# One hybrid decoder layer on eight cores: key and value tiles cut to what each core's rows need

### What does this kernel compute?

```python
D_MODEL, SEQ, DEC_BATCH, DEC_SEQ, PAST_LEN, PAGE_SIZE = 2048, 512, 8, 4, 2048, 128
N_HEADS, HEAD_DIM, D_FF = 16, 64, 5632
...
def in_proj(x, norm_g, w_in, q_g, k_g):
    h = rms_norm(x, norm_g) @ w_in
    q, k, v, u, g_attn, g_pool = jnp.split(h, cuts, axis=-1)
    q = rms_norm(q.reshape(b, t, N_HEADS, HEAD_DIM), q_g)
    k = rms_norm(k.reshape(b, t, N_HEADS, HEAD_DIM), k_g)
...
def stick_breaking(q, k, v, sb_bias, q_pos, k_pos):
    z = jnp.einsum('bthd,bshd->bhts', q, k) * (HEAD_DIM ** -0.5)
    z = z + sb_bias[None, :, None, None]
    causal = k_pos[None, :] < q_pos[:, None]
    log_keep = jnp.where(causal, jax.nn.log_sigmoid(-z), 0.0)
    after = lax.cumsum(log_keep, axis=3, reverse=True) - log_keep
    a = jnp.exp(jnp.where(causal, jax.nn.log_sigmoid(z) + after, -jnp.inf))
    return jnp.einsum('bhts,bshd->bthd', a, v)
...
def merge_and_ffn(x, o_attn, o_pool, g_attn, g_pool, w_attn_proj, w_out, norm2_g, w_gate_up, w_down):
    a = o_attn.reshape(b, t, ATTN_WIDTH) @ w_attn_proj
    mixed = jax.nn.sigmoid(g_attn) * a + jax.nn.sigmoid(g_pool) * o_pool
    h = x + mixed @ w_out
    gate, up = jnp.split(rms_norm(h, norm2_g) @ w_gate_up, 2, axis=-1)
    return h + (jax.nn.silu(gate) * up) @ w_down
```

### What does the change do?

The 60-row program is made three times, with 4, 3 and 2 tiles of keys and values. A core takes the one that reaches back from its last row to token 0: parts 1 and 2 end at tokens 152 and 212 (2 tiles), parts 3 and 4 at 272 and 332 (3 tiles), parts 5 to 7 at 392, 452 and 512 (4 tiles). The input, mask, score width, key and value work and the turns of keys shrink with the tiles; buffers that others share room with keep their place through `SPACE`, which is 512 for all three. With fewer tiles than ticks, `ticks_after` spreads the four ticks of a value chunk over its tiles. `PART_OF` says which part a core has; it is the order of the cores, as it was. Each engine now tests the role up to three times before its program starts.

```diff
+        s.SPACE = TOKENS if halves else s.SEQ
...
+    def ticks_after(s, n, b):
+        if STREAM[n][0] != KV or TICKS[n] == 1 or not s.HALVES or b == s.NB - 1:
+            return range(0)
+        return range(TICK[n] + b * KV_TICKS // s.NB, TICK[n] + (b + 1) * KV_TICKS // s.NB)
+
+    def within(s, tick):
+        n = PLACE_OF[tick]
+        return any(tick in s.ticks_after(n, b) for b in range(s.NB - 1))
+
...
-        behind = lambda tick: PLACE_OF[tick] + (tick == END[PLACE_OF[tick]] or not s.HALVES)
+        behind = lambda tick: PLACE_OF[tick] + (not s.within(tick))
...
-        return {NEW: NT, CACHE: GP * PAGE, PROMPT: COL}[s.kind_of(u)]
+        return {NEW: NT, CACHE: GP * PAGE, PROMPT: s.SEQ if s.HALVES else COL}[s.kind_of(u)]
...
 FEW = 64 - NT
 MANY = TOKENS - (CORES - 1) * FEW
-ROLES = [Role("few", MANY, FEW, TOKENS, True, 3.5, 1, 6, 2, 5, 3), Role("many", 0, MANY, P, False, 4.5, 1, 5, 4, 3, 3)]
+FEW_ROLES = {tiles: Role(f"few{tiles}", FEW, tiles * P, True, 3.5, 1, 6, 2, 5, 3) for tiles in (4, 3, 2)}
+ROLES = [*FEW_ROLES.values(), Role("many", MANY, P, False, 4.5, 1, 5, 4, 3, 3)]
 MOST = max(s.ROWS for s in ROLES)
 C_WIDTH = max(s.C_WIDTH for s in ROLES)
-role_of = lambda core: ROLES[core == 0]
+
+PART_OF = list(range(CORES))
+end_of = lambda part: MANY + FEW * part
+role_of = lambda core: FEW_ROLES[ceil(end_of(PART_OF[core]) / P)] if PART_OF[core] else ROLES[-1]
...
-        x_parts = (("xb_hi", [P, KD, s.TOK], F32R), ("xb_lo", [P, KD, s.TOK], F32R))
+        x_parts = (("xb_hi", [P, KD, s.SPACE + NT], F32R), ("xb_lo", [P, KD, s.SPACE + NT], F32R))
...
-            (("kT", [P, PAIRS, s.SEQ], F32), ("v", [P, 2, s.NB, COL], F32), ("kTs", [P, PAIRS, NT], F32),
+            (("kT", [P, PAIRS, s.SPACE], F32), ("v", [P, 2, s.SPACE // P, COL], F32), ("kTs", [P, PAIRS, NT], F32),
...
-                        if s.NB == KV_TICKS and b < s.NB - 1 and TICKS[n] > 1:
-                            steps(TICK[n] + b)
+                        for t in s.ticks_after(n, b):
+                            steps(t)
...
-                            mm = nc.tensor.matmul(z, mem.qblk[:, part, :], mem.kT[:, part, :], start=True, stop=True)
+                            mm = nc.tensor.matmul(z, mem.qblk[:, part, :], mem.kT[:, part, 0:s.SEQ], start=True, stop=True)
...
-                    for t in range(TICK[n] if s.NB < KV_TICKS else END[n], END[n] + 1):
-                        steps(t)
+                    for t in range(TICK[n], END[n] + 1):
+                        if not s.within(t):
+                            steps(t)
...
-        few, many = (programs(s) for s in ROLES)
+        made = [programs(s) for s in ROLES]
 
         def by_role(engine, k):
-
-            with engine.If(engine.value_load(a["role"]) == 0):
-                few[k](engine)
-            with engine.Else():
-                many[k](engine)
+            role = engine.value_load(a["role"])
+
+            def choose(i):
+                if i == len(made) - 1:
+                    made[i][k](engine)
+                    return
+                with engine.If(role == i):
+                    made[i][k](engine)
+                with engine.Else():
+                    choose(i + 1)
+
+            choose(0)
 
         with nc.Block(no_gpsimd_drain=True) as block:
```

More of the change, by code:

```diff
@@ L144, with __init__ @@
 class Role:
-    def __init__(s, name, start, own, seq, halves, every, held, raw, parts, ahead, ahead_v):
-        s.name, s.START, s.OWN, s.SEQ = name, start, own, seq
+    def __init__(s, name, own, seq, halves, every, held, raw, parts, ahead, ahead_v):
+        s.name, s.OWN, s.SEQ = name, own, seq
         s.HALVES = halves
@@ L318, in constants @@
     c[:, C_ROW], c[:, C_BACK] = r, PAGE - 1 - r
-    c[:, C_HALO] = float(core > 0)
+    c[:, C_HALO] = float(PART_OF[core] > 0)
     c[:, C_EPS] = EPS
@@ L339, in prompt_order @@
 def prompt_order(core):
-    end = MANY + FEW * core
-    return (end - 1 - np.arange(TOKENS)) % TOKENS
+    return (end_of(PART_OF[core]) - 1 - np.arange(TOKENS)) % TOKENS
 class Memory:
@@ L423, in __init__ @@
         self.nat, self.hsq, self.silu, self.hid = nats[:-2], nats[-2:], late[0:2], late[2:4]
-        under_kT = [("under_kT", [P, PAIRS, s.SEQ], F32)]
+        under_kT = [("under_kT", [P, PAIRS, s.SPACE], F32)]
         in_kT = landing(2) if s.HALVES else [pad("sample", 148192 - 148064)] + landing(3)
         (self.kT, self.v, self.kTs, self.vs), (self.x_raw,), after, under_v, more_pair, in_kT = region(
-            (("kT", [P, PAIRS, s.SEQ], F32), ("v", [P, 2, s.NB, COL], F32), ("kTs", [P, PAIRS, NT], F32),
+            (("kT", [P, PAIRS, s.SPACE], F32), ("v", [P, 2, s.SPACE // P, COL], F32), ("kTs", [P, PAIRS, NT], F32),
              ("vs", [S_TILE + NT, AW], F32)),
@@ L431, in __init__ @@
                 landing(7) if s.HALVES else [both("o_x", PAIRS)]),
-            [pad("kT", 4 * PAIRS * s.SEQ)] + list(in_values) if s.HALVES else (),
-            [pad("kT_v", 4 * PAIRS * s.SEQ), ("w_hi_v", chunk, F32R), ("w_lo_v", chunk, F32R)] if s.HALVES else (),
+            [pad("kT", 4 * PAIRS * s.SPACE)] + list(in_values) if s.HALVES else (),
+            [pad("kT_v", 4 * PAIRS * s.SPACE), ("w_hi_v", chunk, F32R), ("w_lo_v", chunk, F32R)] if s.HALVES else (),
             in_kT if s.HALVES else [pad("mix", 8 * KD * s.ROWS)] + in_kT)
@@ L442, in __init__ @@
         if s.HALVES:
-            two_tiles = 4 * KC * s.TOK
+            two_tiles = 4 * KC * (s.SPACE + NT)
             padded = lambda name: [spec for i, here in enumerate(landing(4))
@@ L939, in normed_input @@
                     for kt in range(KC * i, KC * i + KC):
-                        nc.scalar.activation(mem.xb_hi[:, kt, :], mem.x_raw[:, kt, :], ACT.Copy,
+                        nc.scalar.activation(mem.xb_hi[:, kt, 0:s.TOK], mem.x_raw[:, kt, :], ACT.Copy,
                                              scale=mem.par[:, G_1 + kt:G_1 + kt + 1]).then_inc(x_hi_made, 1)
@@ L1243, in input_rest @@
                         nc.vector.scalar_tensor_tensor(
-                            out=mem.xb_lo[:, kt, :], in0=mem.x_raw[:, kt, :], scalar=mem.par[:, G_1 + kt:G_1 + kt + 1],
-                            in1=mem.xb_hi[:, kt, :].bitcast(F32), op0=ALU.mult, op1=ALU.subtract).then_inc(x_lo_made, 1)
+                            out=mem.xb_lo[:, kt, 0:s.TOK], in0=mem.x_raw[:, kt, :], scalar=mem.par[:, G_1 + kt:G_1 + kt + 1],
+                            in1=mem.xb_hi[:, kt, 0:s.TOK].bitcast(F32), op0=ALU.mult, op1=ALU.subtract).then_inc(x_lo_made, 1)
                 def row_indices():
@@ L1778 @@
     rows = [role_of(c) for c in range(CORES)]
-    prompt = lambda name: np.concatenate([got[c][name][:s.OWN][::-1] for c, s in enumerate(rows)])
+    by_part = sorted(range(CORES), key=lambda c: PART_OF[c])
+    prompt = lambda name: np.concatenate([got[c][name][:rows[c].OWN][::-1] for c in by_part])
     sample = lambda name: np.stack([got[c][name][s.OWN:s.ROWS][::-1] for c, s in enumerate(rows)])
-    y_prompt = np.concatenate([got[c]["y"][NT:s.ROWS][::-1] for c, s in enumerate(rows)])
+    y_prompt = np.concatenate([got[c]["y"][NT:rows[c].ROWS][::-1] for c in by_part])
     y_sample = np.stack([got[c]["y"][0:NT][::-1] for c in range(CORES)])
     return (y_prompt[None], y_sample, prompt("k_new").reshape(1, 1, TOKENS, H, HD),
-            prompt("v_new").reshape(1, 1, TOKENS, H, HD), got[CORES - 1]["u_new"][:HIST][::-1][None, None],
+            prompt("v_new").reshape(1, 1, TOKENS, H, HD), got[by_part[-1]]["u_new"][:HIST][::-1][None, None],
             sample("k_new").reshape(1, CORES, NT, H, HD), sample("v_new").reshape(1, CORES, NT, H, HD),
```

### What did one profiled run look like?

One profiled execution on the slowest core, in us unless ns is written; L12 is line 12 of the kernel. 1 busy time (PEld: TensorE's weight loads), 2 busy tenths in 40 slices (PEclk: granted clock), 3 DMA queues, 4 the chain that ended last, 5 costly groups with the idle time before them and its releaser, 6 DMA issues.

```text
span 869.8 us, 8355 instructions; the slowest of 8 cores (839.8 to 869.8 us)
## 1 busy us (share of the span) xinstructions
PE 693.1 (80%) x3327; PEld 285.5 (33%) x3327; DVE 218.3 (25%) x326; ACT 198.4 (23%) x328; POOL 74.1 (9%) x82
## 2 busy tenths in 40 slices
PE   3899899998989797996898676767667767676764
PEld 2455455555656465652232111111111111111110
DVE  4721441218556545415221000000000000000000
ACT  4511522125555643424112010110101010000000
POOL 4730000000321332000000000000000000000000
PEclk9999899999999999997999999999999999999998
DMA  7999889826776869989999999999999999999994
GB/s 232 332 328 292 269 297 278 275 81 197 247 223 217 265 218 322 343 264 339 326 338 336 326 339 327 345 325 341 326 343 320 345 318 348 316 342 317 348 316 174
DMA packets 71070, 257.28 MB, mean 296 GB/s; under 512 B 8249, under 2 KB 8377, under 8 KB 70896
## 3 DMA queue, kind: packets, MB, share of 16 engines
q1 hardware_dynamic: 66000, 239.19, 83.9%
q0 software_dynamic: 5024, 17.49, 6.2%
HBM read 255.52 MB, written 1.17 MB: 295 GB/s over the span
## 4 chain that ended last, share of the span: by engine, by line
DMA 52%; PE 36%; DVE 5%; ACT 3%; issue 2%; SPq 2%; POOL 0%; DVEq 0%; ACTq 0%; POOLq 0%
DMA few_raw<-weights 45%; PE ps L658 18%; PE ps L719 11%; DMA few_x_own<-x_own 3%; DMA few_x_raw<-xT 2%; DMA few_vc<-cache_v,few_index_v 2%; PE ps L687 2%; PE ps L863 1%; SPq L628 1%; ACT few_w_hi L935 1%; PE ps L790 1%; PE ps L804 1%; PE ps L758 1%; PE ps L820 0%; PE ps L836 0%
## 5 line engine op out<-in xcount | busy, mean ns | idle before, releaser
L719 PE MATMUL ps<-few_raw,few_h_x 128*64 128x512 f32 x704 | 190.2, 626 | 77.2 <-DMA few_raw<-weights 76.4
L658 PE MATMUL ps<-few_w_hi,few_xb_hi 128*128 128x512 f32 x274 | 118.8, 434 | 17.9 <-DVE few_w_lo L1237 17.9
L719 PE MATMUL ps<-few_raw,few_act_x 128*64 128x512 f32 x352 | 94.9, 617 | 41.2 <-DMA few_raw<-weights 40.6
L658 PE MATMUL ps<-few_w_hi,few_xb_lo 128*128 128x512 f32 x274 | 109.8, 401 | 0.0
L719 PEld LDWEIGHTS ps<-few_raw,few_h_x 128*64 128x64 f32 x704 | 36.6, 136 | 222.0 <-DMA few_raw<-weights 214.5
L658 PE MATMUL ps<-few_w_lo,few_xb_hi 128*128 128x512 f32 x274 | 109.3, 399 | 0.0
L719 PE MATMUL ps<-few_raw,few_xq 128*64 128x512 f32 x320 | 75.9, 611 | 2.6 <-POOL few_xq L1580 2.6
L1237 DVE TENSOR_TENSOR few_w_lo<-few_raw,few_w_hi 128x1024 fp32r<-128x1024 f32 x41 | 52.4, 1278 | 78.2 <-ACT few_w_hi L935 78.2
L658 PEld LDWEIGHTS ps<-few_w_hi,few_xb_hi 128*128 128x128 f32 x274 | 52.3, 191 | 52.8 <-DVE few_w_lo L1237 22.4
L935 ACT CAST few_w_hi<-few_raw 128x1024 fp32r<-128x1024 f32 x41 | 42.7, 1042 | 66.8 <-DMA few_raw<-weights 34.5
L658 PEld LDWEIGHTS ps<-few_w_lo,few_xb_hi 128*128 128x128 f32 x274 | 52.0, 190 | 13.2
(11 more groups left out here) (175 smaller groups left out, 513.9 us busy)
## 6 DMA issues: line engine op xcount, KB each, us to landing
few_raw<-weights SPq DMA_DIRECT2D x444, 512.0 KB, 18.5
few_x_raw<-xT SPq DMA_DIRECT2D x8, 516.0 KB, 14.2
few_psc<-pool_scale SPq DMA_DIRECT2D x1, 512.0 KB, 6.5
few_x_own<-x_own SPq DMA_DIRECT2D x1, 512.0 KB, 21.8
y<-few_y SPq DMA_DIRECT2D x4, 128.0 KB, 12.2
few_const<-const SPq DMA_DIRECT2D x1, 462.5 KB, 12.1
few_kc<-cache_k,few_index_k POOLq DMA_INDIRECT x16
few_vc<-cache_v,few_index_v POOLq DMA_INDIRECT x16, 9.6
```

What stands on the lines that cost most here:

```text
L658: mm = nc.tensor.matmul(out, x, w[:, k, :], start=start and i == 0, stop=stop and i == 2)
L719: mm = nc.tensor.matmul(bank(i)[k * s.ROWS:(k + 1) * s.ROWS, :], operand(i)[:, at, 0:s.ROWS], raw(n)[:, k, :], start=j == 0, stop=kt >= BL ...
```

### How fast was the old version?

| | before |
|---|---|
| time, median of 3 runs | 879.99 us (875.57 to 881.41) |
| span of the profiled execution, slowest core (core 2) | 869.8 us |
| spans of cores 0 to 7 | 839.8, 855.2, 869.8, 863.8, 865.4, 868.9, 861.1, 868.8 us |
| busy, core 2: PE, PEld, DVE, ACT, POOL | 80%, 33%, 25%, 23%, 9% |
| DMA, core 2 | 257.28 MB, mean 296 GB/s |
| DMA share, core 7: 100 to 200, 200 to 300, 300 to 400, 500 to 600 us | 0.80, 0.76, 0.87, 1.00 |
| GB/s, core 7, same stretches | 235, 226, 281, 335 |
| chain that ended last, core 2 | DMA 52%, PE 36% |

### What happened to the run time?

New time over old: 0.996, so close to no change.

The changed kernel takes 877.05 us (median of 20 runs, 874.36 to 897.67) beside 881.4 us for the kernel before on the same chip: ratio 0.996, 95% interval 0.9947 to 0.9973. It is faster by 0.4%. An execution in which the cores of a die show a lower granted clock and take some per cent longer (one of the 20 here, 897.67 us) is left out of the ratios, of their intervals and of the mean spans, so a ratio can differ from the quotient of the two medians (0.995 here) by up to 0.2%. The profiled executions of before and after come from different occasions, so their spans (869.8 and 876.7 us) are not set against each other; which cores end when can be read from each alone.

The account below looks back on a forecast made before the run. It took TensorE to set each 60-row core's pace up to about 400 us, then the weight stream at 330 to 335 GB/s. Sum: 879.99 - 1 - 1 + 0 = 878 us, 80% range 869 to 885 us.

Parts of the forecast that it names:

- 79 us of TensorE work per tile: Key and value matmuls on cores 1 to 4: one tile is 64 of 256 groups, about 79 us of PE work.
- Taking core 2 out of the maximum gives 1 us: End of the kernel: cores 7 (868.8 us) and 5 (868.9 us) stand within 1 us of core 2 (869.8 us).
- a second microsecond: In the sum 879.99 - 1 - 1 + 0 = 878 us, the other 1 us taken off.
- Core 7 gets nothing, the neighbour of an early core gains a few us: Weight stream: freed bandwidth goes to the pair neighbour only; core 7 gets nothing, core 5 may gain a few us.
- A few more branches, under 1 us: Start of the kernel: a few more branches are added, costing under 1 us.
- The named way to slower: Cores 1 to 4 draw full rate between 100 and 400 us, delaying cores 5 to 7: 890 us; slower by over 1% 0.08.
- The larger code: Instruction fetch: the larger code is fetched more slowly, the other way to 890 us; slower by over 1% 0.08.
- bandwidth handed on by the die or the chip: Late cores: if a whole die shared bandwidth, core 7 would win 5 to 10 us, about 870 us.

### Why was the prediction right, and where its terms were off?

**The time.** The prediction said 878 us, 2 us below the kernel before, most likely within 1%; measured were 877.05 us and a ratio of 0.996 (0.9947 to 0.9973). That the time came within 1 us is in part luck: the forecast started from 879.99 us, while the kernel before measured 881.4 us over more executions, and the gain forecast was less than half of the 4.4 us between the medians (3.5 us by the ratio). The two errors partly cancel. The main cause is the one that it named: the cores that set the time kept all their work. Core 7 still has 274 matmuls per pass of keys and values, as before, and one of cores 6 and 7 ended last in each of 19 executions, at mean spans of 873.8 and 872.0 us, while the cores with two and three tiles ended at 813 to 837 us. What the change took away, 79 us of TensorE work per tile, lay on cores that no longer end last. With the tile cut alone undone, the four programs kept, the ratio was 1.0003. Even on those cores a tile was worth less than its TensorE work: on another chip core 4, one tile shorter, went from 868.2 to 833.5 us, 35 us, as it comes to the rate of its weight stream sooner (from 300 to 400 us a DMA share of 1.00 with three tiles, 0.89 before).

**"Taking core 2 out of the maximum gives 1 us."** The mechanism held, the size was read from one execution. Over 23 executions of the kernel before, the slowest core changed from one to the next and the largest of all cores averaged 870.5 us, the larger of cores 6 and 7 868.4 us; on another chip it was 875.2 and 873.2 us. The maximum over two cores instead of all is worth 2.0 us, 0.23%, twice the term. The sum also takes off a second microsecond for which the prediction names no source; that the two together come to the 2 us of the maximum is luck.

**"Core 7 gets nothing, the neighbour of an early core gains a few us."** The direction was right. On one chip core 5, whose neighbour now has three tiles, went from 869.8 to 860.1 us, 9.7 us and not a few; once the neighbour had ended it moved 412 GB/s. Cores 6 and 7 went from 872.2 and 869.4 to 866.7 and 870.4 us. When cores 1 to 5 were all given two tiles, three of them leaving out keys and values that they need, so that cores 3, 4 and 5 ended at about 821 us, cores 6 and 7 stayed at 868.9 and 869.6 us and the kernel at a ratio of 0.9948, no better than the changed kernel on that chip (0.9942). When the four-tile parts were instead placed so that each had an early neighbour, with the same programs, the kernel took 859.29 us beside 872.89 us, ratio 0.9862. That is why the change gave so little: the bandwidth that an early core leaves showed only on the one core beside it, and in the changed kernel the two latest cores sit beside each other. The rate after the neighbour has ended, 412 instead of 334 GB/s for some 27 us, explains about 6 of the 10.5 us by which core 7 was shorter there than in the kernel before; the rest isn't located.

**"A few more branches, under 1 us."** Wrong in size, and without effect only because the four-tile program stood first. Cores 5 to 7 issued their first load at 2.2 us as before; core 0 did at 12.4 us instead of 5.2 to 6.6, cores 1 and 2 at 11 to 12 us. With all 60-row cores on four tiles and the four programs kept, core 0 was hurt (853.0 instead of 843.4 us) and the kernel stayed at a ratio of 1.0003. With the four-tile program last in the nest the late cores began at 15 to 19 us and the kernel took 883.51 us, ratio 1.0123 where the changed kernel has 0.996: some 14 us by the difference of the ratios.

**The named way to slower**, early cores drawing their full rate between 100 and 400 us and delaying the others, isn't seen: cores 6 and 7 did not become slower, neither in the changed kernel nor with five early cores. Where core 6 with three tiles drew 283 GB/s from 200 to 300 us instead of 229 to 231, core 7 beside it moved 222 GB/s (224 and 226 before). The larger code is a real cost, but only of the programs behind the first.

**What stays open.** The maximum explains 2 us. Another 0.4 us lies outside the spans: the time less the largest span was 2.2 us in the kernel before and 1.8 us in every kernel with four programs, also in the one without the tile cut. The interval of the ratio on the first chip allows 2.4 to 4.7 us and that on the last 3.3 to 6.8 us. On the last chip the rest shows as cores 6 and 7 being themselves 1.6 to 2.3 us shorter, no more with five cores cut to two tiles than with the changed kernel, at a standard error of 0.8 to 1.0 us. If bandwidth handed on by the die or the chip were its cause, it should have grown with the relief; no run here says what the cause is, and scatter isn't ruled out.

### What carries over to other kernels?

Before work is cut on some cores, list the cores that set the time over several executions, and ask what their immediate neighbours do: here a core that ended early helped the one beside it and, as far as the runs show, no other, so slow parts belong beside fast ones. One profile names a slowest core almost by chance when six are alike; the maximum of two instead of six is worth 2 us at a scatter of 3 us per core. And where several programs share a launch behind tests of a role, the one that sets the time goes first.

### What did the runs show of the hardware?

A core whose neighbour of the pair had ended moved 412 to 413 GB/s, with both streaming 327 to 334 GB/s each from 600 to 800 us. The first load of a program went out at 2.2 to 2.3 us as the first in the nest, at 5.2 to 6.6 us as the second, 8 to 13 us as the third and 12 to 19 us as the fourth. In the changed kernel 0, 11, 19 and 26 instruction packets were fetched in the first 24 us. For a launch of 870 us the last place costs more than the whole tile cut gave.
